# Norm statistics taken during the residual updates, K transposed instead of projected twice, and half of the head norms on VectorE

### Which function is being tuned?

```python
def trunk_layer(x, cond, grid, C0, n0, m0, ...):          # 4 layers
    u = rmsnorm(x, g_norm1) * (1 + sc1) + sh1
    xp, su, sv, q, k, v, o_pre, gate_pre, br_pre = split(u @ w_in)
    ...                                                    # pooling branch, gating branch
    # mLSTM branch: k * HEAD_DIM**-0.5, chunkwise scans forward and backward, h = h_f + h_b
    h = h * rsqrt(mean(h * h, axis=-1) + EPS) * g_mlstm    # per head of 128
    y_c = sigmoid(o_pre) * h
    merged = sum_r sigmoid(gate_r) * (y_r @ w_branch[r])
    x = x + gt1 * (merged @ w_out)
    u2 = rmsnorm(x, g_norm2) * (1 + sc2) + sh2
    x = x + gt2 * (square(relu(u2 @ w_ff1)) @ w_ff2)
y = rmsnorm(x, g_final)                                    # after the last layer
```

### What was edited?

The Square of a chunk is now issued right after the residual update of that chunk (`stats_hook`), and its summing matmul one group later among the matmuls of `w_out` or of the last quarter of `w_ff2`; two PSUM banks are kept for the sums until `rstd_from_stats` has read them. Only the first norm of the first layer still uses `ms_rstd`. `k_tm` is made from `kf_fm` by 32 transposes per layer (matmuls with the identity). In the head norm the odd tiles form their sum of squares by a multiply and a reduction on VectorE; the even tiles keep four Squares with accumulation on ScalarE.

```diff
+        def _stats_mm(sq, bsq, h):
+            pi = stat["banks"][h]
+            c = stat["cnt"][h]
+            P.op("pe", lambda e: e.matmul(psv(pi), lhsT=ones_mean_bf[:], rhs=sq[:], start=(c == 0), stop=(c == KC - 1)),
+                 reads=[bsq, bf("ones_mean_bf")], writes=[bps[pi]])
+            stat["cnt"][h] += 1
+
+        def stats_hook(n, h):
+            if stat["pending"] is not None:
+                _stats_mm(*stat["pending"])
+            k = stat["k"]
+            stat["k"] += 1
+            sq, bsq = tmp_b[k % 2], bf(f"tmpb{k % 2}")
+            P.op("act", lambda e: e.activation(out=sq[:], in_=x_fm[:, n, h * 512:(h + 1) * 512], func=AF.Square),
+                 reads=[bx[n][h]], writes=[bsq])
+            stat["pending"] = (sq, bsq, h)
+
+        def stats_finish():
+            if stat["pending"] is not None:
+                _stats_mm(*stat["pending"])
+                stat["pending"] = None
+
+        def rstd_from_stats(h):
+            pi = stat["banks"][h]
+            P.op("act", lambda e: e.activation(out=ftile[2][:], in_=psv(pi), func=AF.Ln, bias=EPS), reads=[bps[pi]], writes=[bft[2]])
+            P.op("act", lambda e: e.activation(out=ftile[2][:], in_=ftile[2][:], func=AF.Exp, scale=-0.5), reads=[bft[2]], writes=[bft[2]])
+            ps_reserved.discard(pi)
...
-                ms_rstd(h)
+                if pre:
+                    rstd_from_stats(h)
+                else:
+                    ms_rstd(h)
...
-            proj_tm(wv, wb_, 512, lambda pi, t: copy_evac(k_tm[:, t, :], psv(pi), [bps[pi]], [b_kt], scale=ksc))
+            for t in range(NT):
+                pi = ps_next()
+                for hd in range(4):
+                    P.op("pe", lambda e, pi=pi, hd=hd, t=t: e.matmul(
+                        psv(pi)[:, hd * 128:(hd + 1) * 128], lhsT=kf_fm[:, hd, t * 128:(t + 1) * 128], rhs=ident_bf[:],
+                        start=True, stop=True), reads=[b_kf, bf("ident_bf")], writes=[bps[pi]])
+                copy_evac(k_tm[:, t, :], psv(pi), [bps[pi]], [b_kt])
...
-                for hd in range(4):
-                    P.op("act", lambda e, t=t, hd=hd, hss=hss: e.activation(
-                        out=junk[:, hd * 128:(hd + 1) * 128], in_=h_tm[:, t, hd, :], func=AF.Square, accum_out=hss[:, hd:hd + 1]),
-                        reads=[b_h], writes=[bjunk[hd], bf(f"hss{t % 2}_{hd}")], extra=[bhss.last_write] + list(bhss.reads))
+                if t % 2 == 0:
+                    for hd in range(4):
...
+                else:
+                    P.op("dve", lambda e, t=t, hsq=hsq: e.tensor_tensor(
+                        out=hsq[:].rearrange("p (h e) -> p h e", h=4), in0=h_tm[:, t, :, :], in1=h_tm[:, t, :, :], op=ALU.mult),
+                        reads=[b_h], writes=[bhsq])
+                    P.op("dve", lambda e, hsq=hsq, hss=hss: e.tensor_reduce(
+                        out=hss, in_=hsq[:].rearrange("p (h e) -> p h e", h=4), axis=AX.X, op=ALU.add),
+                        reads=[bhsq], writes=[bf(f"hss{t % 2}_{hd}") for hd in range(4)], extra=[bhss.last_write] + list(bhss.reads))
...
+            stats_begin()
             for cg in range(2):
                 wv, wb_ = load_w(w_out[l, :, cg * 512:(cg + 1) * 512].rearrange("(k p) n -> p k n", p=128), KC, 512)
...
+                        stats_hook(n, h)
+            stats_finish()
...
+                if kg == 3:
+                    stats_begin()
                 for cg in range(2):
...
+                            if kg == 3:
+                                stats_hook(n, h)
+            stats_finish()
...
-            ms_rstd(h)
+            rstd_from_stats(h)
             for c in range(KC):
```

More of the change, by code:

```diff
@@ L354, in build_program @@
         ps_rr = [0]
+        ps_reserved = set()
         def ps_next():
-            i = ps_rr[0] % 8
-            ps_rr[0] += 1
-            return i
+            while True:
+                i = ps_rr[0] % 8
+                ps_rr[0] += 1
+                if i not in ps_reserved:
+                    return i
         ws_rr = [0]
@@ L466, in ms_rstd, with stats_begin, rmsnorm_to_u @@
             P.op("act", lambda e: e.activation(out=ftile[2][:], in_=ftile[2][:], func=AF.Exp, scale=-0.5), reads=[bft[2]], writes=[bft[2]])
-        def rmsnorm_to_u(l, which):
+        stat = {"banks": None, "pending": None, "cnt": [0, 0], "k": 0}
+        def stats_begin():
+            a = ps_next()
+            ps_reserved.add(a)
+            b = ps_next()
+            ps_reserved.add(b)
+            stat["banks"] = [a, b]
+            stat["pending"] = None
+            stat["cnt"] = [0, 0]
+        def _stats_mm(sq, bsq, h):
[16 more added lines that the diff above has]
+                _stats_mm(*stat["pending"])
+                stat["pending"] = None
+        def rstd_from_stats(h):
[3 more added lines that the diff above has]
+            ps_reserved.discard(pi)
+        def rmsnorm_to_u(l, which, pre=True):
             shoff = 0 if which == 0 else 24
@@ L512, in layer @@
             P.dma("sp", gml_rep[:], g_mlstm[l, :].partition_broadcast(128), writes=[bf("gml_rep")])
-            rmsnorm_to_u(l, 0)
+            rmsnorm_to_u(l, 0, pre=(l > 0))
             if l == 0:
@@ L848, in layer @@
                 hss, bhss = hss2[:, t % 2, :], bf(f"hss{t % 2}")
-                for hd in range(4):
-                    P.op("act", lambda e, t=t, hd=hd, hss=hss: e.activation(
-                        out=junk[:, hd * 128:(hd + 1) * 128], in_=h_tm[:, t, hd, :], func=AF.Square, accum_out=hss[:, hd:hd + 1]),
-                        reads=[b_h], writes=[bjunk[hd], bf(f"hss{t % 2}_{hd}")], extra=[bhss.last_write] + list(bhss.reads))
+                if t % 2 == 0:
+                    for hd in range(4):
+                        P.op("act", lambda e, t=t, hd=hd, hss=hss: e.activation(
+                            out=junk[:, hd * 128:(hd + 1) * 128], in_=h_tm[:, t, hd, :], func=AF.Square, accum_out=hss[:, hd:hd + 1]),
+                            reads=[b_h], writes=[bjunk[hd], bf(f"hss{t % 2}_{hd}")], extra=[bhss.last_write] + list(bhss.reads))
+                else:
[5 more added lines that the diff above has]
+                        reads=[bhsq], writes=[bf(f"hss{t % 2}_{hd}") for hd in range(4)], extra=[bhss.last_write] + list(bhss.reads))
                 P.op("act", lambda e, hss=hss: e.activation(out=hss, in_=hss, func=AF.Ln, scale=1.0 / 128, bias=EPS),
```

### Where does the old version spend its time?

One profiled execution on the slowest core, in us unless ns is written; L12 is line 12 of the kernel. 1 busy time (PEld: TensorE's weight loads), 2 busy tenths in 40 slices (PEclk: granted clock), 3 DMA queues, 4 the chain that ended last, 5 costly groups with the idle time before them and its releaser, 6 DMA issues.

```text
span 3288.0 us, 41054 instructions; the slowest of 8 cores (3281.9 to 3288.0 us)
## 1 busy us (share of the span) xinstructions
PE 2602.3 (79%) x13315; PEld 1245.3 (38%) x13512; DVE 1472.2 (45%) x3098; ACT 785.1 (24%) x1563; POOL 206.0 (6%) x244
## 2 busy tenths in 40 slices
PE   3975769799795659979988485978989757597997
PEld 3442424344343324434434142433434424242444
DVE  2247744333325854433332783443332477443333
ACT  2301222411320132141141113232124012323112
POOL 1010000000001000000000000000000100000000
PEclk7975679899896559989988656989999755798998
DMA  8556515445346633534434661553453461153451
GB/s 143 78 133 109 97 26 83 61 68 77 54 63 157 112 55 61 84 52 73 73 57 86 128 114 33 77 77 55 74 81 52 128 109 40 26 84 59 70 77 52
DMA packets 222008, 258.17 MB, mean 79 GB/s; under 512 B 12904, under 2 KB 202344, under 8 KB 221800
## 3 DMA queue, kind: packets, MB, share of 16 engines
q0 software_dynamic: 207104, 227.69, 43.2%
q1 hardware_dynamic: 14696, 27.85, 2.7%
HBM read 436.99 MB, written 12.65 MB: 137 GB/s over the span
## 4 chain that ended last, share of the span: by engine, by line
PE 70%; DVE 14%; ACT 8%; issue 6%; DMA 1%; DVEq 1%; ACTq 0%; SPq 0%
PE psum L941 13%; PE psum L957 13%; PE psum L884 10%; PE psum L496 8%; PE psum L889 5%; PE psum L487 5%; PE psum L922 3%; ACT s_u_fm L477 3%; PE psum L781 2%; PE psum L777 2%; DVE s_p0t L703 2%; DVE s_ftile L564 1%; PE psum L435 1%; PE psum L463 1%; ACT s_tmpb L461 1%
## 5 line engine op out<-in xcount | busy, mean ns | idle before, releaser
L941 PE MATMUL psum<-s_u_fm,s_wslot 128*128 128x512 bf16 x2008 | 457.1, 387 | 28.8 <-ACT s_u_fm L477 26.7
L957 PE MATMUL psum<-s_arena,s_wslot 128*128 128x512 bf16 x2008 | 441.8, 379 | 29.5 <-DVE s_arena L947 27.6
L884 PE MATMUL psum<-s_u_fm,s_wslot 128*128 128x512 bf16 x1504 | 365.5, 383 | 2.4 <-issue 0.9
L960 DVE SCALAR_TENSOR_TENSOR s_x_fm<-psum,s_modfm,s_x_fm 128x512 f32<-128x512 f32 x256 | 192.4, 752 | 270.2 <-PE psum L957 270.2
L941 PEld LDWEIGHTS psum<-s_u_fm,s_wslot 128*128 128x128 bf16 x2048 | 203.2, 99 | 280.0 <-issue 46.7
L945 ACT ACTIVATE s_tmpb<-psum 128x512 bf16<-128x512 f32 x256 | 152.8, 597 | 649.2 <-PE psum L941 646.9
L496 PE MATMUL psum<-s_wslot,s_u_fm 128*128 128x512 bf16 x1251 | 293.1, 394 | 13.9 <-DVE s_dn L833 5.3
L957 PEld LDWEIGHTS psum<-s_arena,s_wslot 128*128 128x128 bf16 x2048 | 199.2, 98 | 272.1 <-issue 34.1
L947 DVE TENSOR_TENSOR s_arena<-s_tmpb 128x512 bf16<-128x512 bf16 x256 | 108.9, 425 | 352.1 <-ACT s_tmpb L945 352.1
L884 PEld LDWEIGHTS psum<-s_u_fm,s_wslot 128*128 128x128 bf16 x1536 | 151.8, 99 | 184.2 <-issue 6.7
L893 ACT ACTIVATE s_ftile<-psum 128x512 f32<-128x512 f32 x192 | 114.7, 597 | 369.9 <-PE psum L884 355.2
(11 more groups left out here) (137 smaller groups left out, 2700.0 us busy)
## 6 DMA issues: line engine op xcount, KB each, us to landing
s_wslot<-w_ff POOLq DMA_DIRECT2D x64, 1024.0 KB, 9.1
s_wslot<-w_in POOLq DMA_DIRECT2D x52, 1024.0 KB, 9.9
s_wslot<-w_ada POOLq DMA_DIRECT2D x48, 1024.0 KB, 10.8
s_wslot<-poolm POOLq DMA_DIRECT2D x32, 1024.0 KB, 8.0
s_wslot<-w_branch POOLq DMA_DIRECT2D x24, 512.0 KB, 11.6
s_cin<-cinit SPq DMA_DIRECT2D x32, 258.0 KB, 7.8
c_out<-s_Cfin SPq DMA_DIRECT2D x32, 258.0 KB, 8.3
s_wslot<-w_out POOLq DMA_DIRECT2D x8, 1024.0 KB, 12.9
```

Of the source, the lines that this page charges most:

```text
L884: P.op("pe", lambda e, pg=pg, kc=kc, n4=n4, hs=hs, wbv=wbv: e.matmul(psv(pg), lhsT=wbv[:, kc, n4 * 128:(n4 + 1) * 128], rhs=u_fm[:, kc, hs ...
L941: P.op("pe", lambda e, pi=pi, kc=kc, n4=n4, hs=hs, wv=wv: e.matmul(psv(pi), lhsT=wv[:, kc, n4 * 128:(n4 + 1) * 128], rhs=u_fm[:, kc, hs], ...
L957: P.op("pe", lambda e, pi=pi, kc=kc, n4=n4, hs=hs, wv=wv, hb=hb: e.matmul(psv(pi), lhsT=wv[:, kc, n4 * 128:(n4 + 1) * 128], rhs=hb[:, kc, hs],
L960: P.op("dve", lambda e, pi=pi, n=n, hs=hs: e.scalar_tensor_tensor(out=x_fm[:, n, hs], in0=psv(pi), scalar=modfm[:, l, 40 + n:41 + n], in1= ...
```

### How long did it take before?

| | |
|---|---|
| median of 2 runs | 3289.31 us (3288.83 to 3289.8) |
| profiled execution | 3289.59 us; span of its slowest core 3288.0 us |
| busy: TensorE / VectorE / ScalarE | 2602.3 us (79%) / 1472.2 us (45%) / 785.1 us (24%) |
| chain that ended last | PE 70%, DVE 14%, ACT 8%, issue 6%, DMA 1% |
| TensorE waits, head norm (L866 for L862) | 141.4 us in 32 waits |
| TensorE waits, statistics (L463 for the Squares of L461) | 115.5 us in 64 waits |
| 1396 to 1427 us (norm after `w_out`, second layer) | PE busy 10.32 of 31.00 us, granted clock 0.63 |
| 1200 to 1240 us (head norm, second layer) | PE busy 4.91 of 40.00 us, granted clock 0.53 |
| 955 to 983 us (projections of K and V) | PE busy 27.84 of 28.00 us, granted clock 1.00 |

### What was predicted before the run?

The prediction took TensorE to bound the projections and a chain of ScalarE and VectorE to set the pace at each norm. Its sum was 3289 - 44 - 39 + 36 = 3242 us, range 3215 to 3265.

### Faster or slower?

The edit saved 1.5% of the run time.

The changed kernel takes 0.985 of the time of the kernel before, with a 95% interval of 0.9837 to 0.9862. That is 49 us off 3288.3 us; its times lie between 3237.1 and 3242.8 us. Executions in which one die ran longer at a lower granted clock are left out of every time in this document, and as the profiled one was such an execution (0.79 on one die, 0.83 on the other), every row of after is read from core 5, on the undisturbed die. Its span is 3231.9 us, where the same core took 3285.8 us before.

What follows compares the result with a forecast made beforehand.

Steps and rivals of the forecast that it cites:

- Norm statistics: At the norms: Squares leave the chain, net 6.2 us at each of seven norms, 43 us, plus 1 us at the final norm.
- K: In k_tm: 64 matmuls, 14 us a layer, become 32 transposes, 3.3 us plus 1 us wait; gains 39 us in all.
- Head norm: In the head norm: VectorE sums lengthen each odd tile's chain by about 2.2 us; 16 odd tiles cost about 36 us.
- The way to the other side: Summing matmuls waiting for update plus Square stall TensorE by 0.5 us at some 120 places; time about 3302 us.

Runs made afterwards that it cites:

- run 32: Not a follow-up run: "run" is a verb here, and 32 is the number of matmuls with 128 columns that take 1.95 us.

### Why was the prediction right?

The measured outcome, 1.5% faster, is the sum of two gains and one loss, each of which was undone or moved alone: norm statistics that no longer stand in the gaps (about 42 us gained), K transposed instead of projected a second time (45 us gained), and the odd tiles' sums of squares in the head norm, which stand in VectorE's way (34.5 us lost). The forecast was 3242 us (3215 to 3265); the kernel took 3237 to 3243 us.

- **Norm statistics, forecast -44 us; about -42 us.** The forecast took 9.6 us off the gap at each of seven norms, paid 3.4 us back in the stage ahead for the summing matmuls, and gave the final norm 1 us. With the statistics alone put back into a stage of their own at each norm, the kernel took 3280.4 us, 0.9979 of the time of before instead of 0.985. The reason given holds: before, the Squares of the last chunks of one half and all Squares of the other stood in a gap in which TensorE had little to do (busy for 10.32 of 31.00 us). With each Square behind its residual update, the gap after `w_out` fell from 31.1 to 22.2 us in the second layer. What stays is Ln, Exp and two rounds of eight scales at 0.9 us a chunk. On one core of the two traces the gaps closed by 69.6 us, and `w_out` and the last quarter of `w_ff2`, which now hold the summing matmuls, grew by 27.8 us: a net of 41.8 us. That net flatters the change a little, as 3.4 us of `w_out` before went with a lower granted clock (0.94 in two layers); against the same stages with the statistics put back, the payback is 31.2 us. The final norm gave 3.7 us before its share of that payback, so about nothing net; the forecast had only guessed 1 us.
- **K, forecast -39 us; -43.5 us in the trace, 45 us between the runs.** This was the term sized worst, on the safe side. The forecast priced a transpose at 0.10 us, the busy time of 128 matmuls of the same shape divided by their number. That group came in bursts of four with waits between them. Within a burst the matmuls start 55 ns apart there too; but the busy time counts the last one of every four in full, 0.22 us. Back to back, 32 take 1.95 us, 0.061 us each, at a granted clock of 1.00. With the 1.0 us wait for the last evacuation of the feature-major K they make 2.95 us a layer, where the forecast had 4.3 us (3.3 us and the wait of 1 us). The Trainium skill, page TensorE: Matmul & The Clock Gate, section Back-to-back issue gap, gives for a warm matmul, as the gap of an isolated one, its columns / 2.4 + 2.5 ns, 56 ns for 128 and 216 ns for 512. The trace agrees with both (starts 55 to 56 ns apart, and 27.64 us / 128 = 216 ns). The same section's "sustained" 81 and 131 ns are not what these stages show, and the measurement decides.
- **Head norm, forecast +36 us; +34 to +35 us.** With the head norm put back alone the kernel took 3203.5 us, 0.9745. The forecast named the mechanism: before, ScalarE had squared the odd tile while VectorE scaled the even one, so that the odd tile was ready when its turn came. The change moved this free work onto VectorE, behind the even tile's evacuation, and put Ln and Exp behind it. That lengthens a pair of tiles from 9.6 to 11.8 us, sixteen times (16 times the forecast's 2.2 us is 35 us; it wrote 36). Issuing the very same VectorE operations ahead of the even tile's scaling took 3203.7 us, ratio 0.9748, which is all of the loss back. So the loss is the order, not the 1.37 us of VectorE work per odd tile (0.68 and 0.69 us for multiply and reduction). The Trainium skill, page PSUM — Partial Sum Buffer, section Engine vs sequencer instructions, says that the queues of ScalarE and VectorE are strictly first in, first out; the two traces agree, since the same operations in another order gave 9.62 us a pair instead of 11.82 us.
- **The way to the other side.** The forecast feared that each summing matmul would stall TensorE, for +60 us. That did not come. With the statistics apart the two stages take 219.3 us over the four layers (eight times 27.41 us); with the change they take 250.5 us, 31.2 us more. Of the 128 summing matmuls 112 lie between a stage's first matmul and its last, and take 24.2 us at 0.216 us. So 7.0 us is all that the feared stalls can be. But the delay by one group has no room to spare. The forecast set 1.5 us for update and Square against 1.73 us of matmuls. In the trace a summing matmul starts 2.22 us after the start of its group's last matmul, with handovers between the engines as well as the update of 0.75 us and the Square of 0.63 us. That holds for twelve of the sixteen in `w_out` of the second layer, the very last one among them, which has no other matmuls to wait for. The ten matmul starts in between would take 2.16 us. Whether a delay by two groups would win back the 7.0 us, no run tested.

The three parts, undone one at a time, give -42, -45 and +34.5 us, together -52.5 us, against 49 us for the whole change and 53.9 us on one core of the two traces. The 3.5 us between the runs are within the interval of the whole change alone (4 us to either side), so no interaction of the parts is seen. The forecast's sum (47 us gained) came closer to the 49 us than its parts did: K was 4.5 to 6 us too low, the statistics some 2 us too high and the loss about 1.5 us too high, and that the whole came out below the sum of the parts is luck for the forecast.

### What carries over to other kernels?

A small gain can be two good parts and a bad one: price each part on its own chain, and time it alone. Here leaving the head norm as it was gives 2.55% instead of 1.5%. Work that moves to another engine should be judged by what it stands behind in that engine's order; ScalarE's Squares of the odd tiles were free where they were, and their work became free on VectorE too once it was issued into a wait. Statistics taken as the data is produced paid here, where the matmuls in which they hide (2.16 us) are about as long as the chain that feeds them (2.22 us); how they do with a much longer chain was not run. Their matmuls must still be paid for.

### What did the runs show of the hardware?

Matmuls with 128 columns, each with a new stationary operand, run 32 in 1.95 us at a granted clock of 1.00, starting 55 to 56 ns apart. The 0.10 us read as busy time per matmul from a group in bursts of four was 1.7 times too much, though within a burst those started 55 ns apart as well.
